# Mixture-of-experts layers: weight ring filled by a fixed table, one load held back, last two blocks summed by products

## What was changed

The ring's order of loads and the place of each load come from two tables (`WEIGHT_ORDER`: unit, matrix, side; `PLACES`), and a load waits for whatever held its place before. In the first group's new order the split unit's down matrix (`020`) stands ahead of the pair's second matrices (`130`, `131`), and the next split unit's first matrix (`210`) ahead of the pair's last one (`121`); the later groups are drawn forward in like manner. The layer's second load waits until the first two blocks of rows are gathered. The ranks are dealt out anew: the eighth split unit is now rank 15, and the pairs are (7, 8), (9, 10), (11, 12) and (13, 14). The last two blocks, no longer one, are kept on the chip: twice as many `place_mix` products sum them, the earlier block's products stand before the last down products, and these now go one column half after the other, each half with its own gating and addition. The gather of the other rows starts after 13 blocks are stored, no longer 14, and no longer uses a ring place. In the first group the second block's first turn of a pair's rows comes after the second half of the first matrix.

```diff
...
-    unit = [((0,), (0, 1)), ((8, 9), (11,)), ((1,), (2, 3)), ((10, 11), (12,)), ((2,), (4, 5)), ((12, 13), (13,)),
-            ((3,), (6,)), ((4,), (7,)), ((5,), (8,)), ((6,), (9,)), ((7,), (10,)), ((14, 15), (14,))]
+    unit = [((0,), (0, 1)), ((7, 8), (10,)), ((1,), (2, 3)), ((9, 10), (11,)), ((2,), (4, 5)), ((11, 12), (12,)),
+            ((3,), (6,)), ((4,), (7,)), ((5,), (8,)), ((6,), (9,)), ((15,), (14,)), ((13, 14), (13,))]
...
-LATE = NB - 1
+LATE = (NB - 2, NB - 1)
+EARLY = NB - 2
...
-SLOT_OF = [(u, w, side) for u, w in PHASES for side in range(2 if PAIR[u] else 1)]
+WEIGHT_ORDER = "010 030 110 111 020 130 131 120 210 121 230 310 311 330 220 331 410 320 321 510 430 511 420 530 531 610 520 521 630 710 620 730 810 720 830 910 820 930 1010 920 1030 1110 1020 1111 1130 1131 1120 1121"
+PLACES = (0, 1, 2, 3, 0, 1, 2, 3, 0, 1, 2, 0, 1, 3, 2, 0, 1, 2, 0, 3, 1, 0, 2, 1, 0, 3, 2, 0, 1, 3, 0, 2, 1, 3, 0, 2, 1, 3, 0, 2, 1, 3, 0, 2, 1, 0, 2, 3)
+SLOT_OF = [(int(name[:-2]), name[-2], int(name[-1])) for name in WEIGHT_ORDER.split()]
+USE_OF = [PLACES[:m + 1].count(place) for m, place in enumerate(PLACES)]
+HELD_BEFORE = [max((n for n in range(m) if PLACES[n] == place), default=None) for m, place in enumerate(PLACES)]
...
-            return ring_end[:, :] if m % RING == SLOTS else S.w.ring[:, (n0 + m % RING) % SLOTS, :]
+            return ring_end[:, :] if PLACES[m] == SLOTS else S.w.ring[:, (n0 + PLACES[m]) % SLOTS, :]
...
-        first_rows = slot(SLOT_AT[LAST, "3", 1])[:, 0:NT * D].rearrange("p (a d) -> p a d", a=NT)
-        pick_rows = (first_rows, xg)
...
-                    if m >= RING:
-                        released(sp, m - RING)
+                    if m == 1:
+                        for b in range(2):
+                            sp.wait_ge(gathered[b], 16)
+                    if HELD_BEFORE[m] is not None:
+                        released(sp, HELD_BEFORE[m])
                     src = w_dram[w][bass.ds(expert[r], 1), :, :].rearrange("e p (k n) -> p (e k) n", k=steps[w])
-                    sp.dma_start(slot(m).rearrange("p (k n) -> p k n", k=steps[w]), src).then_inc(loaded[m % RING], 16)
+                    sp.dma_start(slot(m).rearrange("p (k n) -> p k n", k=steps[w]), src).then_inc(loaded[PLACES[m]], 16)
                 for j in range(SLOTS):
-                    m = N - RING + (j - N) % RING
-                    if m == SLOT_AT[LAST, "3", 1]:
-                        sp.wait_ge(added, NT)
-                    released(sp, m)
+                    released(sp, max(m for m in range(N) if PLACES[m] == j))
...
+                        up(a, "1", 1)
+                        turn_x(jq, 0)
                     else:
                         up(a, "1", 0)
-                    turn_x(jq, 0)
-                    up(a, "1", 1)
+                        turn_x(jq, 0)
+                        up(a, "1", 1)
...
-                turn_hidden(LATE - 1)
+                turn_hidden(late_job)
                 up_pair(LAST, "1", 4, KD)
                 down(LAST - 1, 0)
                 down(LAST - 1, 1)
                 up_pair(LAST, "3", 0, KD)
-                pe.wait_ge(mixed, NT)
-                for a in range(NT):
-                    last = nc.tensor.transpose(S.ps[:, XB, a * P:(a + 1) * P], ohs[:, a, :], ident)
+                pe.wait_ge(mixed, 2 * NT)
+                for b in range(2):
+                    for a in range(NT):
+                        last = nc.tensor.transpose(S.ps[:, XB, (b * NT + a) * P:(b * NT + a + 1) * P], ohs[:, (1 - b) * NT + a, :], ident)
                 last.then_inc(mix_turned, 1)
-                turn_hidden(LATE)
-                down_pair(LAST, 0, FF // P)
+                turn_hidden(last_job)
+
+                def combine(b, a, c):
+
+                    return nc.tensor.matmul(S.ps[:, LANES[1 - a][c], :], place_mix[:, b * NT + a, :], y[:, LATE[b] % 2, c * 512:(c + 1) * 512],
+                                            start=(b == 0), stop=(b == 1))
                 pe.wait_ge(mix_moved, 1)
                 pe.wait_ge(last_gated, 1)
-                pe.wait_ge(y_moved, LATE)
+                pe.wait_ge(y_moved, EARLY)
                 for a in range(NT):
                     for c in range(2):
-                        last = nc.tensor.matmul(S.ps[:, LANES[a][c], :], place_mix[:, a, :], y[:, LATE % 2, c * 512:(c + 1) * 512], start=True, stop=True)
-                    last.then_inc(combined, 1)
+                        combine(0, a, c)
+                weights = raw(LAST, "2")
+                pe.wait_ge(gt_high, last_job + 1)
+                for c in range(2):
+                    for f in range(FF // P):
+                        for side in range(2):
+                            half = slice(64 * side, 64 * side + 64)
+                            last = nc.tensor.matmul(S.ps[half, LANES[2][c], :], gp[:, f, half], weights[side][:, f, c * 512:(c + 1) * 512],
+                                                    start=(f == 0), stop=(f == FF // P - 1))
+                    last.then_inc((late_half, plain_spent)[c], 1)
+                for c in range(2):
+                    pe.wait_ge(last_gated, c + 2)
+                    for a in range(NT):
+                        combine(1, a, c).then_inc(combined, 1)
...
-                hidden_high(LATE - 1)
-                silu(LATE)
-                out(LATE - 1)
+                hidden_high(late_job)
+                silu(last_job)
                 act.wait_ge(mix_turned, 1)
-                act.activation(place_mix[:, :, :].rearrange("p j t -> p (j t)"), S.ps[:, XB, 0:NT * P], ACT.Copy).then_inc(mix_moved, 1)
-                hidden_high(LATE)
+                spent_by(act, (LAST, "3"))
+                act.activation(place_mix[:, :, :].rearrange("p j t -> p (j t)"), S.ps[:, XB, :], ACT.Copy).then_inc(mix_moved, 1)
+                hidden_high(last_job)
...
-                for i in range(9, LATE - 1):
+                for i in range(9, EARLY):
                     if i + 4 < NB:
                         gather(i + 4)
                     store(i)
-                store(LATE - 1)
 
                 for b in range(2):
-                    pool.wait_ge(y_stored[b], 16 * ((LATE + 1 - b) // 2))
+                    pool.wait_ge(y_stored[b], 16 * ((EARLY + 1 - b) // 2))
                 pool.wait_ge(placed, 4)
-                pool.wait_ge(plain_spent, PLAIN_AT[LAST, "3"] + 1)
-                for q in (0, NT, 1, NT + 1):
-                    nc.gpsimd.indirect_dma_start(pick_rows[q // NT][:, q % NT, :], None, rows_of_y,
-                                                 bass.IndirectOffsetOnAxis(ap=yix[:, q:q + 1], axis=0)).then_inc(y_in[q], 16)
+                pool.wait_ge(xt_turned, 2 * NB)
+                for a in range(NT):
+                    if a:
+                        pool.wait_ge(added, a)
+                    for j in range(2):
+                        nc.gpsimd.indirect_dma_start(xg[:, j, :], None, rows_of_y,
+                                                     bass.IndirectOffsetOnAxis(ap=yix[:, j * NT + a:j * NT + a + 1], axis=0)).then_inc(y_in[j * NT + a], 16)
...
-                link(nc.vector.scalar_tensor_tensor(base[:, :], rank[:, :], 8.0, rank[:, :], ALU.min, ALU.add))
+                link(nc.vector.scalar_tensor_tensor(base[:, :], rank[:, :], 7.0, rank[:, :], ALU.min, ALU.add))
...
-                    link(nc.vector.scalar_tensor_tensor(gone[:, :], blk, late_block, yrow[:, :], ALU.is_equal, ALU.mult))
-                    link(nc.vector.tensor_tensor(yrow[:, :], yrow[:, :], gone[:, :], ALU.subtract))
+                    link(nc.vector.tensor_scalar(late[:, 2, :], blk, float(EARLY), None, ALU.is_lt))
+                    link(nc.vector.tensor_tensor(yrow[:, :], yrow[:, :], late[:, 2, :], ALU.mult))
                     nc.vector.tensor_copy(yix[:, :], yrow[:, :]).then_inc(placed, 1)
-                    link(nc.vector.scalar_tensor_tensor(late[:, 0, :], blk, late_block, weight, ALU.is_equal, ALU.mult))
-                    link(nc.vector.tensor_tensor(late[:, 1, :], weight, late[:, 0, :], ALU.subtract))
+                    for b in range(2):
+                        link(nc.vector.scalar_tensor_tensor(late[:, b, :], blk, float(JOBS[LATE[b]][1]), weight, ALU.is_equal, ALU.mult))
+                    link(nc.vector.tensor_tensor(late[:, 2, :], late[:, 2, :], weight, ALU.mult))
 
                 def mixes():
 
                     for a in range(NT):
-                        link(nc.vector.tensor_scalar(ohs[:, a, :], ohs[:, a, :], late[:, 0, a:a + 1], None, ALU.mult))
-                        nc.vector.scalar_tensor_tensor(ohs[:, a, :], ohs[:, NT + a, :], late[:, 0, NT + a:NT + a + 1],
-                                                       ohs[:, a, :], ALU.mult, ALU.add).then_inc(mixed, 1)
+                        first, second = ohs[:, a, :], ohs[:, NT + a, :]
+                        if a:
+                            dve.wait_ge(mixed, 2 * a)
```

(69 more changed lines are left out.)

## The program it belongs to

```python
def hier_moe(h, w_router_group, w_router_expert, w1, w3, w2):
    ...
    p_group = jax.nn.softmax((tok @ w_router_group).astype(jnp.float32), axis=-1)
    grp = jnp.argmax(p_group, axis=-1).astype(jnp.int32)
    ...
    top_p, top_i = lax.top_k(jax.nn.softmax(e_logits, axis=-1), MOE_TOP_K)
    weight = p_grp_sel * top_p / jnp.sum(top_p, axis=-1, keepdims=True)
    expert = grp[:, None] * MOE_EXPERTS_PER_GROUP + top_i.astype(jnp.int32)
    y = grouped_expert_ffn(tok, expert, weight.astype(h.dtype), w1, w3, w2)
```

## Where the time went without the edit

| | before |
|---|---|
| median of 3 runs, us | 2616.18 (2610.34 to 2617.38) |
| profiled execution, us | 2610.3 |
| its span, us | 2608.5 |
| mean granted TensorE clock | 0.934 of full speed |
| PE busy | 2174.5 us (83%) |
| VectorE busy | 1435.0 us (55%) |
| ScalarE busy | 584.6 us (22%) |
| moved by DMA | 662.18 MB, mean 254 GB/s |

### Profiler output for the unedited kernel

How to read it: one execution, slowest core, us unless ns; L and a number is a source line. 1 busy time by engine, 2 the same in 40 slices (tenths; PEclk the granted TensorE clock), 3 DMA queues, 4 the chain that set the end, 5 groups by cost and what they waited for, 6 DMA issues and landing times. The chain is left out here.

```text
span 2608.5 us, 28034 instructions
## 1 busy us (share of the span) xinstructions
PE 2174.5 (83%) x10700; PEld 1441.2 (55%) x10700; DVE 1435.0 (55%) x2420; ACT 584.6 (22%) x993; POOL 455.9 (17%) x402
## 2 busy tenths in 40 slices
PE   7788998879987777777979978788979678877797
PEld 6588985555532222222668754445749565544483
DVE  4455643548888885655645642224756565322283
ACT  1311001111111110000113222124610421222272
POOL 1031100113443434342120100000010111000000
PEclk9799999899999999999988989888989879888899
DMA  5721563449999999998560056768865412676796
GB/s 208 256 98 34 209 203 113 158 181 387 422 421 421 421 421 421 422 418 350 180 187 1 1 221 242 287 252 345 359 238 204 152 66 99 267 297 245 280 428 239
DMA packets 142720, 662.18 MB, mean 254 GB/s; under 512 B 15527, under 2 KB 20287, under 8 KB 97371
## 3 DMA queue, kind: packets, MB, share of 16 engines
q1 hardware_dynamic: 94012, 354.09, 35.5%
q0 software_dynamic: 46624, 303.13, 28.7%
q10 hardware_dynamic: 1952, 3.18, 0.4%
HBM read 642.46 MB, written 17.90 MB: 253 GB/s over the span
## 5 line engine op out<-in xcount | busy, mean ns | idle before, releaser
L1605 PE MATMUL psum<-peer_uv_rows,peer_weight_diagonal 128*128 128x512 f32 x932 | 453.3, 615 | 107.0 <-DVE peer_weight_diagonal L1731 106.8
L1605 PEld LDWEIGHTS psum<-peer_uv_rows,peer_weight_diagonal 128*128 128x128 f32 x932 | 161.9, 190 | 388.9 <-DVE peer_weight_diagonal L1731 262.7
L1738 DVE SCALAR_TENSOR_TENSOR peer_uv_rows<-peer_uv_rows,peer_x 128x1024 f32<-128x1024 f32 x233 | 285.6, 1226 | 142.3 <-DMA peer_uv_rows<-peer_uv,peer_index 139.9
L1559 POOL DMA_INDIRECT peer_uv_rows<-peer_uv,peer_index x233 | 241.6, 1037 | 388.6 <-PE psum L1605 331.5
L144 DVE TENSOR_TENSOR moe_weight_parts<-weight_ring,moe_weight_parts 128x2048 fp32r<-128x2048 f32 x68 | 155.2, 2291 | 267.1 <-ACT moe_weight_parts L2596 266.9
L1638 ACT ACTIVATE peer_gelu<-peer_dots 128x1 f32<-128x1 f32 x256 | 51.5, 202 | 547.5 <-DVE peer_uv_rows L1738 496.9
L2596 ACT ACTIVATE moe_weight_parts<-weight_ring 128x2048 fp32r<-128x2048 f32 x68 | 129.0, 1909 | 187.1 <-DMA weight_ring<-moe_w 180.7
L150 PE MATMUL psum<-moe_weight_parts,moe_block_x_parts 128*128 128x512 f32 x352 | 144.7, 411 | 8.0 <-DVE moe_weight_parts L144 6.7
L144 POOL TENSOR_TENSOR project_x_parts<-h_t,project_x_parts 128x1024 fp32r<-128x1024 f32 x16 | 54.1, 3400 | 535.3 <-ACT project_x_parts L627 535.3
L144 DVE TENSOR_TENSOR project_weight_parts<-weight_ring,project_weight_parts 128x2048 fp32r<-128x2048 f32 (+2 forms) x60 | 146.0, 2433 | 2.1
L2715 POOL DMA_INDIRECT h_t<-moe_tokens,moe_block_tokens x30 | 34.4, 1148 | 636.3 <-PE psum L2433 545.6
(11 more groups left out here) (552 smaller groups left out, 4007.1 us busy)
## 6 DMA issues: line engine op xcount, KB each, us to landing
weight_ring<-moe_w SPq DMA_DIRECT2D x72, 2048.0 KB, 13.1
weight_ring<-ada_w SPq DMA_DIRECT2D x24, 2048.0 KB, 8.9
moe_weight_ring_end<-moe_w SPq DMA_DIRECT2D x24, 2048.0 KB
weight_ring<-w_in SPq DMA_DIRECT2D x17, 2048.0 KB, 8.3
weight_ring<-hgrn_w_in SPq DMA_DIRECT2D x8, 2048.0 KB, 8.7
moe_results<-moe_block_out POOLq DMA_DIRECT2D x28, 512.0 KB, 6.2
weight_ring<-nsa_w_in SPq DMA_DIRECT2D x5, 2048.0 KB, 9.0
weight_ring<-peer_wq SPq DMA_DIRECT2D x4, 2048.0 KB, 10.4
```

The source lines that it names most:

```text
L1559: nc.gpsimd.indirect_dma_start(buffer(t), None, S.dram["peer_uv"], bass.IndirectOffsetOnAxis(ap=experts[:, t:t + 1], axis=0)).then_inc(row ...
L1605: last = nc.tensor.matmul(S.ps[:, 2 * a + c, :], diag[:, t % 4, :], v_rows(t)[:, c * BANK:(c + 1) * BANK], start=(i == 0), stop=(i == PICK ...
L1738: nc.vector.scalar_tensor_tensor(u_rows(t), u_rows(t), 1.0, x2[:, t // PICKS, :], ALU.mult, ALU.mult, accum_out=dots[:, t:t + 1]).then_inc ...
```

## Forecast, written ahead of the run

TensorE was taken as busiest in the groups, but standing still behind matrices not landed. Groups 34, head 4 and end 9 make 47 us a layer, 94 for two; less 10 for collisions, about 84 us less: 2532 us, between 2498 and 2566.

## On the chip

Change in run time: -5.2%.

| | before | after |
|---|---|---|
| median, us | 2614.28 (4 runs) | 2477.57 (4 runs, 2471.66 to 2484.7) |
| ratio, 95% interval | | 0.9479 [0.9449, 0.9509] |
| profiled execution / span, us | 2610.3 / 2608.5 | 2479.73 / 2478.1 |
| mean granted clock | 0.934 | 0.953 |
| PE busy, us | 2174.5 | 2139.3 |

The account below looks back on a forecast made before the run.

Parts of the forecast that it names:

- Main cause: In the three grouped stretches, TensorE waits behind the parting of a matrix not landed, 45.3 us in one layer.
- the groups' term: Three grouped stretches of each mixture layer: about three quarters of 45.3 us of TensorE's waits go, 34 us a layer.
- The remaining quarter: In the grouped stretches, the rest of the 45.3 us stays as shorter waits for the pair's own loads.
- collisions: New collisions of loads, since the work runs closer to the DMA's pace, cost 10 us.
- the end: Layer's end: 5.52 us standstill, about half of 5.24 us sums, 3 us load waits and additions go; net 9 us.
- the head: First gather of rows, nearly alone on the DMA engines: 4 of TensorE's 7.3 us wait go in each layer.
- Places or order: In the groups, split matrices wait in turn for a pair's place; the table gives them places that come free early.
- The way to a slower kernel: One queue: a late-place load holds back all behind it, 19.30 us in six groups, 116 us, about 2648 us; slower 0.02.

## Afterwards

### Why the forecast had the right cause and too small a size

**Main cause, right in kind.** The forecast said that TensorE stood still in the grouped stretches because ScalarE and VectorE stood behind the parting of a matrix that had not landed, and that the new load table would end this. The runs show it: the kernel before with the order and place tables alone took 2476.2 us, as little as the whole change (2477.6 us), and the changed kernel with the old order in turn took 2605.2 us. The main cause of the gain is that the split units' weight matrices are loaded earlier, so that the three grouped stretches of each layer take 187.7 us instead of 247.1 us (188.1 instead of 247.4 in the second layer): 118.7 us of the 130.4 us by which the two profiled spans differ (the medians differ by 136.7).

**The step that failed: the groups' term, 34 us a layer, was mis-sized; it measured 59.4 us.** Two things were wrong with it.

First, the share of the waits. Three quarters of 45.3 us of listed waits were forecast to go. TensorE's idle time in the groups fell from 47.3 to 3.8 us, 43.5 us a layer. The remaining quarter, waits for a pair's own loads, did not come there with the table of places; with the new order and places in turn, waits ahead of a pair's products took 8.0 us.

Second, a term was missing: the clock. The forecast priced only idle time. After each standstill TensorE's granted clock was at the half level for part of the next microseconds (mean 0.60 to 0.76 over 7 us in which it was busy throughout), so busy time too shrank when the standstills went: 199.8 to 183.9 us for the same matmuls, 15.9 us a layer, about 31 us in all. That this is real time and not a by-product was shown without touching a load: with otherwise useless products that keep TensorE busy in the waits, the kernel before took 2589.6 us against 2610.4 us, and its groups 236.2 us against 247.1. There 10.9 us of it reached the time, as the waits for data grew meanwhile; in the changed kernel, where TensorE is busy for 183.9 of 187.7 us, the whole of it counts. Sized too long, the same products gave nothing (2616.1 us against 2614.1).

**How the terms add up.** The groups gave 50.7 us more than the 68 forecast for two layers, and the 10 us of collisions did not come; the end gave 13.5 us less than its 18 and the head 3.8 us less than its 8; the single units, not in the sum, gave 1.8 us. From 84 us this leads to 129.2 us, the sum over the stretches. Had the end and the head come as forecast, the miss would have been larger.

**Places or order: half of the step was wrong.** The forecast said that in turn the next split matrix has to wait for a place that a pair's products still hold, which is so, and that the table gives split matrices *places* that come free early. It is the order in the one queue that counts: with the new order and places in turn the kernel took 2492.4 us, and with the old order and each load in the place that comes free first 2611.6 us, no better than 2605.2 us in turn. In the old order a split matrix comes after both matrices of a pair; even when every load takes the place that comes free first, those two take the early ones, and the split matrix gets one that a pair's products still hold. The table of places is worth the last 15 us (2492.4 to 2477.6 us); it lets one of a pair's two matrices come early again.

**New collisions, put at 10 us, did not cost TensorE time in the groups and single units.** The DMA share rose from 0.69 to 0.93 in the groups, and in the first layer the median store of a block there landed after 10.5 us instead of 5.5, but TensorE hardly waited. Where denser loads are likely to have cost something is the end of the layer.

**The end, forecast to give 9 us a layer, gave 4.2 and 0.4.** With the old load order the new end gave about what was forecast: it took 40.6 us instead of 52.0 in the first layer, and 36.6 instead of 43.7 in the second (11.4 and 7.1 us). With the tables the old end already takes 47.0 and 42.0 us (in the first layer a wait of 3.2 us for a matrix of the last pair is gone, and the granted clock there is 0.93 instead of 0.87), and the new one 47.8 and 43.3: the two gains do not add. In the second layer the store of the last early block lets the gather go 10.9 us after its issue, not 3.1 us as with the old order, and the gathered rows, 14.28 us under way in the chain, hold up everything after them. The two halves of the gather run one after the other through one buffer, so moving VectorE's gating of the last block ahead of them changed nothing (2479.8 us); the wait only moved to the last sums. TensorE stood still longer for it (11.1 us in the first layer's end, against 6.3 with the old order) and ran slower (granted clock 0.89 against 1.00). That the earlier weight loads slow the store and the gather fits the traces: the DMA share while the store was under way was 0.85, against 0.41 with the old order, and the queue issued the last two matrices in the microsecond before the gather. It was not tried by itself and stays open. The Trainium skill, "DMA: Bandwidth & Descriptors", section "Queues, rings and completion order", says that each DMA engine takes turns between the queues that have work for it; the longer landings agree with that.

**The head, forecast 4 us a layer, gave 2.1 and 2.0.** Holding the second load cut TensorE's wait for the first rows from 7.3 to 1.5 us, but the stretch is only 2.1 us shorter: 2.3 us of new waiting for the parts made of those rows, 0.7 us before a turn of the pair's rows and 1.1 us before the pair's first product stand behind it. With the old load order the same head was 1.3 us longer than before (33.96 against 32.66 us). There TensorE stood still for 4.9 us before a turn of the pair's rows, while ScalarE waited 10.4 us for the split unit's second matrix, which is the fourth load in that order and the second in the new one.

**The way to a slower kernel** was a load held up by a late place, holding back all behind it in the queue. With the tables no such case is seen in the groups, where the longest wait of TensorE is 3.8 us.

### What to carry to other kernels

When one queue feeds two kinds of consumers, the order of use need not be the best order of loads. Count for each load how much work lies between the moment it can be issued and its first use; a matrix that another engine has to copy into parts first needs more of it than one that the products read directly. Here the split matrices went from two phases ahead to about four, a pair's got no more than before, and that gave nearly all of the gain. Price a standstill of TensorE at its length plus the slower time after it; here 43.5 us of idle time carried another 15.9 us. And do not add up the gain of a load table and of a new end: when loads move earlier, look at what they then run beside, here the last store and gather.

### What the runs showed of the hardware

After standstills of 3.6 to 6.5 us the granted clock was low (0.60 to 0.76 in the next 7 us), although PE was then busy throughout; six or seven useless products in each wait kept it at 0.99 and made the kernel 0.8% faster (ratio 0.9922). One such f32 product of 128x512 took 0.88 us at full clock and shows as two instructions in the profile; reading it as 0.49 us made the first fillers too long by up to 3.1 us each, and cost all that the clock gave back.
